# Projecting a whole 512-token tile at once in the output projection, with the residual rows in the buffer of h

### What does this kernel compute?

```python
mod = c_act @ w_ada[l] + b_ada[l]
shift, scale, gate = jnp.split(mod, 3, axis=-1)
h = _rmsnorm(x, norm_g[l]) * (1.0 + scale[:, None, :]) + shift[:, None, :]
proj = jnp.einsum("bsd,de->bse", h, w_in[l])
a_b, a_c, a_x, a_z, b_v, b_g, b_z = jnp.split(proj, SPLITS, axis=-1)
y_a = a_b * _causal_depthwise_conv(a_c * a_x, conv_a_w[l]) * jax.nn.silu(a_z)
u = b_v * jax.nn.sigmoid(b_g)
u = _causal_depthwise_conv(u, conv_b_w[l]) + conv_b_b[l]
y_b = jax.nn.silu(_layernorm(u, ln_b_g[l], ln_b_b[l])) * jax.nn.silu(b_z)
y = jnp.concatenate([y_a, y_b], axis=-1)
x = x + gate[:, None, :] * jnp.einsum("bse,ed->bsd", y, w_out[l])
...
return _rmsnorm(x, final_g)
```

### What was edited?

`h` becomes a view of a float32 buffer `hx`. The output projection runs once per tile over all four groups of 128 tokens: each W_out slab is used by four groups of matmuls into four PSUM banks, and the residual rows of groups 2 and 3 are loaded into `hx` once the input projection has read h. So 16 slabs of W_out are loaded per tile, not 32, and the two rows of gate and final gain (`gf`) 8 times, not 16. Stage 1 of the next tile is split. Its first pass is still worked in between the column blocks. Its second pass, which writes h into `hx`, comes after the last column block, the final scaling of groups 2 and 3 and their stores; the scaling and stores of groups 0 and 1 come after it. The key `"hrd"` stands for all of h, for its readers and for the loads that overwrite it.

```diff
--- before.py
+++ after.py
@@ -212,7 +212,8 @@
             return st.enter_context(nc.sbuf_tensor(name, shape, dt))
 
         slab = [sb("slab%d" % i, [128, KC, 256], BF16) for i in range(NBUF)]
-        h = sb("h", [128, KC, T], BF16)
+        hx = sb("hx", [128, 2 * D], F32)
+        h = hx.bitcast(BF16).reshape([128, KC, T])
         y = sb("y", [128, KC, T], BF16)
         big = sb("big", [128, 2 * D], F32)
         gf = sb("gf", [128, 2, 512], F32)
@@ -229,8 +230,8 @@
         hh = sb("hh", [128, KC, HALO], BF16)
         cxc = sb("cxc", [128, CA, 2], F32)
         ucar = sb("ucar", [128, CB, 30], F32)
-        ssq = sb("ssq", [128, 2, 8], F32)
-        sst = sb("sst", [128, 2], F32)
+        ssq = sb("ssq", [128, 4, 8], F32)
+        sst = sb("sst", [128, 4], F32)
         cpp = sb("cpp", [128, KC], F32)
         mod = sb("mod", [128, 2 * KC], F32)
         bss = sb("bss", [128, 2 * KC], F32)
@@ -257,10 +258,23 @@
             return big[:, c * T:(c + 1) * T]
 
         def xr(jj):
-            return big[:, jj * D:(jj + 1) * D]
+            return big[:, jj * D:(jj + 1) * D] if jj < 2 else hx[:, (jj - 2) * D:(jj - 1) * D]
+
+        def xr_slice(jj, q):
+            t_, o = (big, jj) if jj < 2 else (hx, jj - 2)
+            return t_[:, o * D + q * 512: o * D + (q + 1) * 512]
+
+        def xr_key(jj, q):
+            return ("big", jj * (D // 512) + q) if jj < 2 else ("hx", jj - 2, q)
 
         def xr_keys(jj):
-            return [("big", jj * (D // 512) + q) for q in range(D // 512)]
+            return [xr_key(jj, q) for q in range(D // 512)]
+
+        def h_keys(kc):
+            ks = [("hx", (kc * 256) // D, ((kc * 256) % D) // 512)]
+            if kc == KC - 1:
+                ks.append("hrd")
+            return ks
 
 
         state = {"gen": 0, "bank": 0, "slab_issued": 0, "slab_used": 0}
@@ -333,10 +347,9 @@
             for c2 in range(CB // 2):
                 slabs.append(("w", [(0, 256, win_v, SEG_BZ + c2 * 256)], cid, wmode(cid)))
                 cid += 1
-            for hf in range(2):
-                for q in range(NQ):
-                    for eh in range(2):
-                        slabs.append(("o", (q, eh), cid + 2 * q + eh, "fill" if (i == 0 and hf == 0) else "cached"))
+            for q in range(NQ):
+                for eh in range(2):
+                    slabs.append(("o", (q, eh), cid + 2 * q + eh, "fill" if i == 0 else "cached"))
 
         def slab_o_view(b):
             return bass.AP(slab[b], 0, [[KC * 256, 128], [512, KH], [1, 512]])
@@ -417,7 +430,7 @@
             S.dma("sp", lambda e, g=g, s=s: e.dma_start(out=gate_ap[:, s * 256:(s + 1) * 256], in_=g[:, 0:256]),
                   reads=[gk], writes=["gate_d"])
 
-        def stage1_gen(i):
+        def stage1_p1(i):
             t0 = i * T
             for g2 in range(KC // 2):
                 xi = g2 % 2
@@ -435,6 +448,9 @@
             ts(rstd1[:], psum[PS_MISC][:, 0:T], 1.0 / D, EPS, ALU.mult, ALU.add, [], ["rstd1", ("ps", PS_MISC)])
             rsqrt_inplace(rstd1[:], "rstd1")
             yield
+
+        def stage1_p2(i):
+            t0 = i * T
             for g2 in range(KC // 2):
                 xi = g2 % 2
                 load("sp", xa[xi][:], xT_v[:, 2 * g2:2 * g2 + 2, t0:t0 + T], [("xa", xi)])
@@ -443,8 +459,7 @@
                     tmp, tk = gen()
                     stt(tmp[:], xa[xi][:, s, :], gs[:, kc:kc + 1], rstd1[:], ALU.mult, ALU.mult,
                         [("xa", xi), "gs", "rstd1"], [tk])
-                    act(h[:, kc, :], tmp[:], AF.Identity, [tk, "mod"], ["h"], bias=shift[:, kc:kc + 1])
-                yield
+                    act(h[:, kc, :], tmp[:], AF.Identity, [tk, "mod"], h_keys(kc), bias=shift[:, kc:kc + 1])
 
         def pump(g, n):
             for _ in range(n):
@@ -474,7 +489,7 @@
         def proj_group(b, piece, halo):
             bank = next_bank()
             pairs = [(slab[b][:, kc, piece * 128:(piece + 1) * 128], h[:, kc, :]) for kc in range(KC)]
-            mm(psum[bank][:, 0:T], pairs, [("slab", b, piece), "h"], [("ps", bank)])
+            mm(psum[bank][:, 0:T], pairs, [("slab", b, piece), "hrd"], [("ps", bank)])
             hb = None
             if halo:
                 hb = next_bank()
@@ -564,27 +579,32 @@
             act(sz[:], psum[b_bz][:, 0:T], AF.Silu, [], [szk, ("ps", b_bz)])
             tt(y[:, CA + c, :], s1[:], sz[:], ALU.mult, [sk, szk], [("y", CA + c)])
 
-        def outproj_half(i, hf, s1g=None, npump=0):
-            rows = [i * T + (2 * hf + jj) * 128 for jj in range(2)]
-            for jj in range(2):
+        def outproj_tile(i, s1g, npump):
+            NB = T // 128
+            order = [2, 3, 0, 1]
+            rows = [i * T + jj * 128 for jj in range(NB)]
+            for jj in (0, 1):
                 load("sp", xr(jj), x_ap[rows[jj]:rows[jj] + 128, :], xr_keys(jj))
             for q in range(NQ):
                 load("sp", gf[:, 0, :], gate_ap[:, q * 512:(q + 1) * 512], ["gf0"], reads=["gate_d"])
                 load("sp", gf[:, 1, :], fg_t.ap()[:, q * 512:(q + 1) * 512], ["gf1"])
-                banks = [next_bank(), next_bank()]
+                if q == 0:
+                    for jj in (2, 3):
+                        load("sp", xr(jj), x_ap[rows[jj]:rows[jj] + 128, :], xr_keys(jj) + ["hrd"])
+                banks = {jj: next_bank() for jj in order}
                 for eh in range(2):
                     b = next_slab()
-                    for jj in range(2):
-                        tcol = (2 * hf + jj) * 128
+                    for jj in order:
+                        tcol = jj * 128
                         pairs = [(y[:, eh * KH + e, tcol:tcol + 128],
                                   bass.AP(slab[b], e * 512, [[KC * 256, 128], [1, 512]])) for e in range(KH)]
                         mm(psum[banks[jj]][:, 0:512], pairs,
                            [("slab", b, 0), ("slab", b, 1)] + [("y", eh * KH + e) for e in range(KH)],
                            [("ps", banks[jj])],
                            start=(eh == 0), stop=(eh == 1))
-                for jj in range(2):
-                    kq = ("big", jj * NQ + q)
-                    xs = big[:, jj * D + q * 512: jj * D + (q + 1) * 512]
+                for jj in order:
+                    kq = xr_key(jj, q)
+                    xs = xr_slice(jj, q)
                     tmp, tk = gen()
                     tt(tmp[:], psum[banks[jj]][:, 0:512], gf[:, 0, :], ALU.mult, ["gf0"], [tk, ("ps", banks[jj])])
                     tt(xs, tmp[:], xs, ALU.add, [tk], [kq])
@@ -592,18 +612,27 @@
                     act(sq[:], xs, AF.Square, [kq], [sqk, ("ssq", jj)], accum_out=ssq[:, jj, q:q + 1])
                     tt(xs, xs, gf[:, 1, :], ALU.mult, ["gf1"], [kq])
                 pump(s1g, npump)
-            for jj in range(2):
+            pump(s1g, 10 ** 6)
+            for jj in order:
                 S.op("dve", lambda e, jj=jj: e.tensor_reduce(out=sst[:, jj:jj + 1], in_=ssq[:, jj, 0:NQ],
                                                             axis=AX.X, op=ALU.add), [("ssq", jj)], ["sst"])
             ts(sst[:], sst[:], 1.0 / D, EPS, ALU.mult, ALU.add, [], ["sst"])
             rsqrt_inplace(sst[:], "sst")
-            for jj in range(2):
+
+            def fin(jj):
                 act(xr(jj), xr(jj), AF.Copy, ["sst"], xr_keys(jj), scale=sst[:, jj:jj + 1])
                 S.dma("act", lambda e, jj=jj: e.dma_start(out=out_ap[rows[jj]:rows[jj] + 128, :], in_=xr(jj)),
                       reads=xr_keys(jj), is_output=True)
+            fin(2)
+            fin(3)
+            if i + 1 < NT:
+                stage1_p2(i + 1)
+            fin(0)
+            fin(1)
 
         stage1_halo()
-        pump(stage1_gen(0), 10 ** 6)
+        pump(stage1_p1(0), 10 ** 6)
+        stage1_p2(0)
         for i in range(NT):
             halo = (i == 0)
             pend_stats = None
@@ -633,11 +662,8 @@
                     ln_finalize()
                 for s in range(2):
                     mixB_2(2 * c2 + s, bz_banks[2 * c2 + s])
-            s1g = stage1_gen(i + 1) if i + 1 < NT else None
-            npump = -(-(KC + 1) // (2 * NQ))
-            outproj_half(i, 0, s1g, npump)
-            outproj_half(i, 1, s1g, npump)
-            pump(s1g, 10 ** 6)
+            s1g = stage1_p1(i + 1) if i + 1 < NT else None
+            outproj_tile(i, s1g, -(-(KC // 2 + 1) // NQ))
         S.finish("act")
         with nc.Block() as block:
             S.emit(block)
```

### What did one profiled run look like?

How to read it: one execution, slowest core, us unless ns; L and a number is a source line. 1 busy time by engine, 2 the same in 40 slices (tenths; PEclk the granted TensorE clock), 3 DMA queues, 4 the chain that set the end, 5 groups by cost and what they waited for, 6 DMA issues and landing times.

```text
span 6394.4 us, 61024 instructions; the slowest of 8 cores (6242.8 to 6394.4 us)
## 1 busy us (share of the span) xinstructions
PE 4535.4 (71%) x23306; PEld 2070.8 (32%) x23306; DVE 2453.0 (38%) x3729; ACT 603.9 (9%) x1017; POOL 559.9 (9%) x556
## 2 busy tenths in 40 slices
PE   0112316777788634678888785799999659999996
PEld 0101203333333211233333332344444224444443
DVE  0000024434444112245544523366664325666522
ACT  0000011000000101110000012200001221000111
POOL 1100101111111000011111100000000000000000
PEclk9998658888889867899999997899999889999998
DMA  9999989999999999899999998733334785333387
GB/s 127 126 122 123 140 137 119 137 118 131 128 139 141 198 224 249 281 214 185 179 186 185 196 274 277 276 152 150 145 145 164 271 282 216 145 145 145 145 282 296
DMA packets 1055296, 1166.66 MB, mean 182 GB/s; under 512 B 674592, under 2 KB 961440, under 8 KB 1010592
## 3 DMA queue, kind: packets, MB, share of 16 engines
q0 software_dynamic: 987136, 989.89, 80.6%
q1 hardware_dynamic: 65568, 139.33, 7.4%
q10 hardware_dynamic: 2304, 33.56, 1.3%
HBM read 1305.32 MB, written 186.65 MB: 233 GB/s over the span
## 4 chain that ended last, share of the span: by engine, by line
DMA 56%; PE 29%; issue 6%; DVE 3%; another core or an unknown queue 2%; ACT 2%; POOL 1%; SPq 0%; DVEq 0%; ACTq 0%; POOLq 0%
PE ps L303 29%; DMA slab<-w_in 18%; DMA wcache<-slab 11%; DMA slab<-w_ada 10%; DMA xa<-xT 7%; DMA slab<-w_out 4%; DMA gf<-gate_d 2%; DMA gf<-fg_bc 2%; DMA out<-big 1%; POOL slab L357 1%; ACT gen L279 1%; DVE big L282 1%; ACT big L279 1%; DVE gen L282 1%
## 5 line engine op out<-in xcount | busy, mean ns | idle before, releaser
L303 PE MATMUL ps<-h,slab 128*128 128x512 bf16 x14336 | 3251.7, 389 | 452.5 <-DMA slab<-w_in 337.4
L303 PEld LDWEIGHTS ps<-h,slab 128*128 128x128 bf16 x14336 | 1422.7, 100 | 2277.3 <-issue 703.8
L303 PE MATMUL ps<-slab,y 128*128 128x512 bf16 (+1 forms) x4608 | 1055.6, 396 | 660.0 <-DVE gen L282 241.1
L303 PEld LDWEIGHTS ps<-slab,y 128*128 128x128 bf16 x4608 | 479.4, 105 | 1238.4 <-issue 785.2
L292 DVE SCALAR_TENSOR_TENSOR big<-ub,wB,acc 128x512 f32<-128x512 f32 x960 | 721.2, 751 | 103.4 <-DVE acc L292 4.1
L292 DVE SCALAR_TENSOR_TENSOR acc<-ub,wB,big 128x512 f32<-128x512 f32 x960 | 721.3, 751 | 102.3 <-DVE big L292 2.3
L279 ACT ACTIVATE gen<-ps 128x512 f32<-128x512 f32 (+1 forms) x292 | 158.6, 551 | 3003.7 <-PE ps L303 2956.0
L303 PE MATMUL ps<-cact_b,slab 128*128 128x1 bf16 x2048 | 63.4, 165 | 504.2 <-DMA slab<-w_ada 499.4
L357 POOL DMA_DIRECT2D slab<-w_in x173 | 291.1, 1684 | 1341.2 <-DMA wcache<-slab 404.3
L350 POOL DMA_DIRECT2D slab<-wcache x243 | 129.3, 532 | 2679.5 <-PE ps L303 2605.7
L282 DVE TENSOR_TENSOR gen<-ps,gf 128x512 f32<-128x512 f32 x128 | 88.0, 688 | 534.7 <-DMA gf<-gate_d 289.4
(11 more groups left out here) (59 smaller groups left out, 1265.4 us busy)
## 6 DMA issues: line engine op xcount, KB each, us to landing
slab<-wcache POOLq DMA_DIRECT2D x243, 2048.0 KB, 10.1
slab<-w_in POOLq DMA_DIRECT2D x160, 1024.0 KB, 29.4
wcache<-slab POOLq DMA_DIRECT2D x72, 2048.0 KB, 21.9
slab<-w_ada POOLq DMA_DIRECT2D x48, 2048.0 KB, 49.3
xa<-xT SPq DMA_DIRECT2D x128, 512.0 KB, 10.5
big<-x SPq DMA_DIRECT2D x16, 2048.0 KB, 12.5
slab<-w_out POOLq DMA_DIRECT2D x16, 2048.0 KB, 41.2
out<-big ACTq DMA_DIRECT2D x16, 2048.0 KB, 9.5
```

What stands on the lines that cost most here:

```text
L303: ins = e.matmul(out, lhsT=l, rhs=r, start=(start and i == 0), stop=(stop and i == n - 1))
```

### What were the times without the change?

| what | value |
|---|---|
| time, median of 2 runs | 6524.06 us (6504.49 to 6543.62) |
| the profiled execution's own time | 6395.92 us |
| its span, slowest of 8 cores | 6394.4 us (6242.8 to 6394.4 us) |
| PE busy | 4535.4 us (71%) |
| DVE busy | 2453.0 us (38%) |
| ACT busy | 603.9 us (9%) |
| chain that ended last | DMA 56%, PE 29% |
| slab<-wcache | x243, 2048.0 KB, 10.1 us to landing |
| xa<-xT | x128, 512.0 KB, 10.5 us to landing |
| out<-big | x16, 2048.0 KB, 9.5 us to landing |
| big<-big,sst on ACT, 128x4096 | 3710 ns each |

### Did it help?

The kernel now needs 5.6% less time.

The time after is 6470.92 us in the median of 11 runs (6174.24 to 6739.31), beside 6662.28 us for the kernel before in 10 runs (6504.49 to 6730.87). In many of these runs the cores of one die worked at a lower granted clock, which draws both medians up; the ratio leaves such runs out and is 0.944, 95% interval 0.932 to 0.957. On the 6524.06 us of before that is 6160 us (0.9442 x 6524.06), with 6078 to 6242 us for the interval. The two fastest of the 11 runs took 6174.24 and 6179.01 us.

The account below looks back on a forecast made before the run. The prediction took the output projection to be held by PE's waits on queued loads, with about 225 us of work per tile. Savings of 125 + 130 + 18 = 273 us, taken as 260, gave 6264 us (6165 to 6390).

Parts of the forecast that it names:

- PE nearly full: Output projection, tiles 1 and 2: longer column blocks and one PSUM group of slack keep PE busy, about 235 us.
- The stretch in which PE stands still: After the projection: last evictions, norm, scaling, store, then the second pass of 45 us; about 65 us per tile, partly overlapped.
- Tiles 1 and 2: Projection plus exposed second pass: 300 us each, 65 us less than before, 130 us in the sum.
- Tile 0: Filling half of 365 us stays, the 190 us half goes, 65 us are exposed: 125 us less.
- Tile 3: Projection from 260 to 230 us, but 12 us for two more rows to scale and drain: 18 us less.
- The step that failed: Output projection: a column block has 27 us of matmuls instead of 14 to cover the same three stage 1 steps.
- The strongest counter-case: Column-block loads still queue, PE's wait grows with its work: projection stays 360 us, 65 us exposed in three tiles, about 6,650 us.

### Why was the prediction nearly right in size, and only partly in its reason?

The prediction was 6264 us (6165 to 6390), 0.960 of the time before, faster with a chance of 0.88. The direction is right. The measured ratio of 0.944 (0.932 to 0.957) stands for 6160 us, with an interval of 6078 to 6242 us: 5 us below the low end of the range, with the two fastest runs, 6174.24 and 6179.01 us, just inside it. By the ratio the gain was 364 us and not the 260 that I took; by the stages of the traces it was 231 us. What lies between the two is not explained and may be scatter: the first 2,100 us are the same code in both kernels, and the begin of the first output projection varied from 1965 to 2284 us over cores and runs.

The main cause of the gain is the volume of the W_out slabs: each is loaded once per tile and serves 512 tokens, not twice for 256. With nothing else altered in the old kernel, loading only half of each cached slab in tiles 1 to 3 took 91, 78 and 21 us from their projections (361, 343 and 258 us), and the kernel went to 0.969 (0.956 to 0.981) of its time. The counter-run agrees: the changed kernel with every slab loaded twice in those tiles took 295, 286 and 234 us for the projections, where it had 235, 229 and 221. That gives back 133 us, with the stretches between the projections and the tail counted; the whole change had gained 137 us there (-126 + 66 - 114 + 65 - 37 + 9). So with the same slab loads the rest of the change is worth about nothing in tiles 1 to 3: what it saves in the projections it pays in the exposed second pass, in which PE stands still while the next tile's h is written. The half slabs in the old order gained 191 us in these tiles, 54 more than the change, because they pay for no such stretch. They leave out half of the slab's values, though: a kernel that uses the whole slab halves these loads only if one load serves all four groups, and that is what the new order is for. Nor do the slabs explain all of the projection: with half slabs the old order still took 265 us in tile 2, where the changed kernel took 229.

Point by point:

- PE nearly full, the output projection about 235 us, in tiles 1 and 2: measured 235 and 229 us with PE busy 98% of them. Right.
- The stretch in which PE stands still, forecast at 65 us per tile: the time from one output projection to the next grew from 816 and 817 to 882 us, 66 and 65 us. Right, and made as forecast: about 20 us until one store has landed, then 42 us of xT loads (45 us when alone in tile 0). The overlap of its first loads was small.
- Tiles 1 and 2, forecast as 65 us less each, 130 in all: measured 60 and 49 us, 109 in all. The forecast set out from the 370 and 359 us of core 6; the medians of the eight cores were 361 and 343 us.
- Tile 0, forecast as 190 us less and 65 us more: the projection went from 539 to 375 us, 164 less, and the time to the next projection grew by 70 us (by 128 us in the other profile of the changed kernel, so this figure is loose), net 94 where 125 were forecast. This term was too large. The half that fills the cache stays at the pace of the DMA engines (DMA share 1.05 before, 1.07 after), and the matmuls of the other half now run under it: PE is busy 244 of 350 us, before 156 of 365. That the bytes set the time here too is read from the traces alone: on core 1 the projection moved 541 us x 246 GB/s = 133 MB before and 350 x 233 = 82 MB after, 4.1 and 4.3 us per MB. No run tested tile 0 by itself.
- Tile 3, forecast 18 us less: 37 us less in the projection and 9 us more in the tail, net 28. PE's busy time was 221 us, not 230.
- The step that failed is the reason given for the full PE, "a column block then has 27 us of matmuls instead of 14 to cover the same three steps". The 27 us block with each slab loaded twice took 286 us in tile 2, not 229; the 14 us block with half slabs took 265 us, not 343. The change lengthens the block and halves the loads at once, so a full PE came out although its reason was wrong; that part was luck. The waits named evictions, and behind these stood the loads of gate, gain and x transposed (xT); I took them for a chain whose length was given. Its length moved with the slab traffic beside it: in tile 2 the xT loads landed after a median of 10.3 us before and 6.0 us with half slabs. (With each slab loaded twice in the new order it was 19.5 us; but with only the second pass moved out, and the slabs as before, it was 18.1 us, so this median also depends on how the loads queue.) Taking most gate and gain loads away, for which VectorE had waited 80 us in tile 2 of core 1, won only 15 us in tile 1 and 17 in tile 2.
- The strongest counter-case, a wait per block that grows with its work, did not come: PE waited 4.8 us in the whole of tile 2 of core 1.

PE hardly ever waited for a slab itself (4.6 us in tile 2 of core 1 before), so the waits by name do not show this cause. Bytes and rate do. These are the projections of tile 2, MB and time as medians of the 8 cores, the rate over them:

| kernel | MB | us | GB/s |
|---|---|---|---|
| before | 100 | 343 | 283 to 302 |
| gate and gain loaded once per half | 94 | 326 | 280 to 299 |
| second pass moved out | 92 | 303 | 298 to 310 |
| the same, residual rows apart | 92 | 300 | 300 to 312 |
| changed, each slab loaded twice | 85 | 286 | 290 to 314 |
| before, half slabs | 69 | 265 | 256 to 266 |
| changed | 53 | 229 | 227 to 231 |

The first five differ in order and in bytes, and their times follow the bytes at 280 to 314 GB/s; in the last two the rate falls as PE becomes the limit. But 300 GB/s is an average and not a measured ceiling: within tile 2 of core 4 of before, windows of 40 us moved between 166 and 378 GB/s. Why five orders reach nearly the same average stays open.

In the Trainium skill, the page "DMA: Bandwidth & Descriptors", section "Specifications", puts the HBM limit per core at about 358 GB/s. The old projections of tiles 1 to 3 ran at 269 to 320 GB/s over the eight cores, 75% to 89% of that figure, at DMA shares of 0.82 to 0.91. The window at 378 GB/s lies above it, so for 40 us on one core it is no ceiling here, and no run shows whether the memory held the average down.

### What carries over to other kernels?

Where a stage runs at a DMA share of 0.8 to 0.9, as these projections did, count its bytes before its waits. Here small loads on another queue were the late ones by name, and the big stream beside them made them so: halving the stream took 78 us from tile 2, taking gate and gain away 17, and reordering a wait in tile 3 nothing. A buffer whose contents are dead during a stage is worth using if it lets a streamed weight serve more rows, even where it forces a serial stretch; price that stretch from a place where it already runs alone (45 us here, 42 us in the new place). Taking the serial stretch without halving the slab loads was a loss of 76 us over two tiles.

### What did the runs show that I had not expected?

- Moving the second pass of stage 1 out from under the matmuls, with the 32 slab loads kept, freed only 43 and 40 us of projection in tiles 1 and 2 and cost 80 and 79 us behind them. In the changed kernel the same stretch cost 65 us. Why it is longer with two halves was not looked into.
- Taking away a wait of 25 to 34 us (residual rows behind a store, in tile 3) won nothing: tile 3 took 267 us, beside 262 with that wait in place.
- xT loads of 512 KB landed after medians from 6.0 to 19.5 us in the same stage, the projection of tile 2, by what flowed beside them and how they were issued.
- The granted clock goes with PE's idle time: on core 1 it was 0.82 and 0.86 in the old projections of tiles 1 and 2, 0.99 in the new ones, and 0.54 to 0.55 in the stretch where PE stands still. PE's busy time for the same matmuls fell with it, from 238.44 to 224.25 us in tile 1 and from 234.44 to 225.24 us in tile 2 of core 1. So filling the waits gave 9 us (tile 2) to 14 us (tile 1) beyond the waits themselves.
